# Mixed layers: part of the output projection is computed in sixteen groups between the steps of the latent attention

### What is the reference?

```python
mixed = jnp.concatenate([r_o * jax.nn.silu(rz), m_o * jax.nn.silu(mz),
                         g_o * jax.nn.silu(gz)], axis=-1)
x = x + gate[:, None, :] * (mixed @ w_out[l])
```

```python
sc = (jnp.einsum('bqhd,bkhd->bhqk', qn, k_nope)
      + jnp.einsum('bqhd,bkd->bhqk', qp, k_pe)).astype(jnp.float32) * scale
sc = jnp.where(mask, sc, -jnp.inf)      # mask: chunks of 64 up to the query's own
p = jax.nn.softmax(sc, axis=-1).astype(v.dtype)
return jnp.einsum('bhqk,bkhe->bqhe', p, v)
```

### What was edited?

For each panel the chunks are divided in two lists. `ahead` holds chunks 0, 1, 6, 7, for panels 4 and 5 also chunk 2, for panels 6 and 7 also chunks 2 and 3; `behind` holds the others. The products with the `ahead` chunks are made in sixteen groups (panel, half of the positions) from step 4 on, their matmuls spread over three places in each step. They collect in a PSUM bank of their own, which is obtained by cutting the attention's output `ov` from two buffers to one. For each group VectorE adds the sum, times the gate, to a half chunk of x (256 KB) that is loaded from DRAM and stored back; two such halves are in flight. After the steps the `behind` chunks are multiplied as before. The panels' weights are loaded and split twice, each time only the chunks wanted; the order of GpSimd's splits and gatings, and of SyncE's loads, changes with it.

```diff
--- before.py
+++ after.py
@@ -1821,7 +1821,8 @@
         nb = len(blocks)
         names = PANEL_SEMS + [
             "landed0", "landed1", "scores", "neg", "exp", "prob", "pt", "pts", "pv", "out", "link", "clear", "mask",
-            "z_in0", "z_in1", "gated", "o_hi", "o_lo", "s_hi", "s_lo", "x_sq", "acc"] + [f"x_ld{n}" for n in range(DK)]
+            "z_in0", "z_in1", "gated", "o_hi", "o_lo", "s_hi", "s_lo", "x_sq", "acc", "early_done", "early_added",
+            "early_x0", "early_x1", "early_st0", "early_st1"] + [f"x_ld{n}" for n in range(DK)]
         with stage(nc, tag, names) as (sems, sb, ps):
             q = self.xT[:, 0:4, :].rearrange("p (u m) s -> p u m s", u=2)
             k = self.xT[:, 4:8, :].rearrange("p (u m) s -> p u m s", u=2)
@@ -1834,12 +1835,42 @@
             st = sb("st", [P, 4, 4, 2])
             sc = ps("sc", [P, 2, S])
             pt = ps("pt", [P, S])
-            ov = ps("ov", [P, 2, HALF])
+            ov = ps("ov", [P, HALF])
+            early_sum = ps("early", [P, HALF])
+            early_x = sb("early_x", [P, 2, HALF])
             pn = Panels(nc, sems, sb, ps, self.ins["w_out"][layer], DK, DK, acc=sc)
             sq = pr[:, 0, 0, :]
             halves = [(u, 0, S) for u in range(units - 1)] + [(units - 1, HALF, S), (units - 1, 0, HALF)]
             done_at = [SB, 2 * SB, 3 * SB, 3 * SB + 4, 4 * SB]
             order = [0, 1, 6, 7, 2, 3, 4, 5]
+            ahead = [[0, 1, 6, 7]] * 4 + [[0, 1, 6, 7, 2]] * 2 + [[0, 1, 6, 7, 2, 3]] * 2
+            behind = [[kk for kk in order if kk not in ahead[p]] for p in range(DK)]
+            units_of = [3 * len(ahead[i // 2]) for i in range(2 * DK)]
+            ends = [sum(units_of[:i + 1]) for i in range(2 * DK)]
+            FROM = 4
+
+            begins = [3 * (FROM + (nb - FROM) * i // (2 * DK)) + 1 for i in range(2 * DK + 1)]
+
+            def early_cut(t, n=0):
+
+                at, done = 3 * t + n, 0
+                for i in range(2 * DK):
+                    done += units_of[i] * min(max(at - begins[i], 0), begins[i + 1] - begins[i]) // (begins[i + 1] - begins[i])
+                return done
+
+            def early_due(t):
+
+                return [i for i in range(2 * DK) if begins[i + 1] == 3 * t + 1]
+
+            def runs(chunks):
+
+                out = []
+                for kk in sorted(chunks):
+                    if out and out[-1][1] == kk:
+                        out[-1][1] = kk + 1
+                    else:
+                        out.append([kk, kk + 1])
+                return out
 
             def cut(b):
                 n = (b + 1) * P
@@ -1858,11 +1889,32 @@
                     def load(p):
                         turn, u = divmod(p, 2)
                         sync.wait_ge(sems[f"w_split{u}"], turn + 1)
-                        sync.dma_start(pn.raw[:, u, :, :].rearrange("p k n -> p (k n)"), self.ins["w_out"][layer, p])\
+                        sync.dma_start(pn.raw[:, u, :, :].rearrange("p k n -> p (k n)"), self.ins["w_out"][layer, p % DK])\
                             .then_inc(sems[f"w_landed{u}"], 16)
 
+                    def early_load(i):
+                        if i < 2 * DK:
+                            n, h = divmod(i, 2)
+                            if i >= 2:
+                                sync.wait_ge(sems[f"early_st{h}"], 16 * n)
+                            sync.dma_start(early_x[:, h, :], self.x_dram[n, :, h * HALF:(h + 1) * HALF])\
+                                .then_inc(sems[f"early_x{h}"], 16)
+
+                    def early_store(i):
+                        n, h = divmod(i, 2)
+                        sync.wait_ge(sems["early_added"], i + 1)
+                        sync.dma_start(self.x_dram[n, :, h * HALF:(h + 1) * HALF], early_x[:, h, :])\
+                            .then_inc(sems[f"early_st{h}"], 16)
+
+                    stored = 0
                     for u in range(units):
                         if u >= 2:
+                            while ends[stored] <= early_cut(SB * (u - 1) - 1):
+                                early_store(stored)
+                                early_load(stored + 2)
+                                if stored % 2 and 4 + stored // 2 < DK:
+                                    load(4 + stored // 2)
+                                stored += 1
                             sync.wait_ge(sems["scores"], 2 * SB * (u - 1))
                         landed = sems[f"landed{u % 2}"]
                         pair = lambda x: x[2 * u:2 * u + 2].rearrange("m d s -> d m s")
@@ -1874,11 +1926,22 @@
                         if u >= 2:
                             sync.wait_ge(sems["gated"], u - 1)
                         sync.dma_start(zg[:, u % 2, :], self.proj[P_GATES + u]).then_inc(sems[f"z_in{u % 2}"], 16)
-                        load(u)
+                        if u < 2:
+                            load(2 * u)
+                            load(2 * u + 1)
+                            early_load(u)
+                    while stored < 2 * DK:
+                        early_store(stored)
+                        early_load(stored + 2)
+                        if stored % 2:
+                            load(4 + stored // 2)
+                        stored += 1
                     sync.wait_ge(sems["scores"], 2 * nb)
+                    for h in range(2):
+                        sync.wait_ge(sems[f"early_st{h}"], 16 * DK)
                     for n in range(DK):
                         sync.dma_start(self.xT[:, n, :], self.x_dram[n]).then_inc(sems[f"x_ld{n}"], 16)
-                    for p in range(units, DK):
+                    for p in range(4 + DK, 2 * DK):
                         load(p)
 
                 @block.gpsimd
@@ -1890,12 +1953,19 @@
                     def weights(p):
                         turn, u = divmod(p, 2)
                         pool.wait_ge(sems[f"w_landed{u}"], 16 * turn + 16)
-                        if turn:
-                            pool.wait_ge(sems[f"panel_done{u}"], turn + 1)
-                        pool.tensor_copy(pn.hi[:, u, :, :], pn.raw[:, u, :, :]).then_inc(sems[f"w_hi{u}"], 1)
+                        if turn >= DK // 2 + 1:
+                            pool.wait_ge(sems[f"panel_done{u}"], turn - DK // 2 + 1)
+                        elif turn:
+                            pool.wait_ge(sems["early_done"], 2 * p - 2)
+                        parts = runs(ahead[p] if p < DK else behind[p - DK])
+                        for j, (a, b) in enumerate(parts):
+                            ins = pool.tensor_copy(pn.hi[:, u, a:b, :], pn.raw[:, u, a:b, :])
+                        ins.then_inc(sems[f"w_hi{u}"], 1)
                         pool.wait_ge(sems[f"w_hi{u}"], turn + 1)
-                        pool.tensor_tensor(pn.lo[:, u, :, :], pn.raw[:, u, :, :], pn.hi[:, u, :, :].bitcast(F32),
-                                           ALU.subtract).then_inc(sems[f"w_split{u}"], 1)
+                        for j, (a, b) in enumerate(parts):
+                            ins = pool.tensor_tensor(pn.lo[:, u, a:b, :], pn.raw[:, u, a:b, :],
+                                                     pn.hi[:, u, a:b, :].bitcast(F32), ALU.subtract)
+                        ins.then_inc(sems[f"w_split{u}"], 1)
 
                     for n in range(4):
                         src, kk = (o_ret, n) if n < 2 else (o_gla, n + 4)
@@ -1904,12 +1974,15 @@
                             .then_inc(sems["s_lo"], 1)
                     weights(0)
                     weights(1)
+                    weights_at = {0: (2, 3), 1: (4, 5), 2: (6, 7), 4: (8, 9)}
                     for i, (u, a, b) in enumerate(halves):
+                        for p in weights_at.get(i, ()):
+                            weights(p)
                         pool.wait_ge(sems["out"], done_at[i])
                         pool.wait_ge(sems[f"z_in{u % 2}"], 16 * (u // 2) + 16)
                         pool.tensor_tensor(o[:, u % 2, a:b], o[:, u % 2, a:b], zg[:, u % 2, a:b], ALU.mult)\
                             .then_inc(sems["gated"], 1)
-                    for p in range(2, DK):
+                    for p in range(10, 2 * DK):
                         weights(p)
 
                 @block.tensor
@@ -1948,21 +2021,33 @@
                             return
                         u, b = blocks[t]
                         pe.wait_ge(sems["pts"], 2 * t + 2)
-                        if t >= 2:
-                            pe.wait_ge(sems["out"], t - 1)
+                        if t:
+                            pe.wait_ge(sems["out"], t)
                         for j in range(b + 1):
                             for m in range(2):
                                 at = u * P + 64 * m
-                                last = pe.matmul(ov[64 * m:64 * m + 64, t % 2, 0:P], v[:, j, at:at + 64],
+                                last = pe.matmul(ov[64 * m:64 * m + 64, 0:P], v[:, j, at:at + 64],
```

(47 more changed lines are left out.)

### Where does the old version spend its time?

How to read it: one execution, slowest core, us unless ns; L and a number is a source line. 1 busy time by engine, 2 the same in 40 slices (tenths; PEclk the granted TensorE clock), 3 DMA queues, 4 the chain that set the end, 5 groups by cost and what they waited for, 6 DMA issues and landing times. The chain is left out here.

```text
span 3806.3 us, 44249 instructions
## 1 busy us (share of the span) xinstructions
PE 3589.7 (94%) x17776; PEld 2828.3 (74%) x17776; DVE 1630.1 (43%) x1906; ACT 1089.5 (29%) x1652; POOL 1157.8 (30%) x666
## 2 busy tenths in 40 slices
PE   7999988999999999999999999899979979998897
PEld 6777757888888888788888888787636768764566
DVE  4666654312121259642121113565546441374653
ACT  2454443101010116521010101215436311343540
POOL 2454511333333336533233323222202122230211
PEclk9999988999999999999999999999989989999998
DMA  4243312111111121211111111131042121212311
GB/s 159 95 141 131 120 70 81 46 50 50 44 50 50 61 83 48 86 50 45 50 50 46 48 50 44 50 128 58 31 127 56 61 100 39 75 37 78 99 62 61
DMA packets 80126, 267.21 MB, mean 70 GB/s; under 512 B 9424, under 2 KB 10608, under 8 KB 79984
## 3 DMA queue, kind: packets, MB, share of 16 engines
q1 hardware_dynamic: 54464, 191.30, 15.2%
q10 hardware_dynamic: 18608, 48.78, 3.8%
q0 software_dynamic: 6912, 25.17, 2.0%
HBM read 214.62 MB, written 46.40 MB: 69 GB/s over the span
## 5 line engine op out<-in xcount | busy, mean ns | idle before, releaser
L690 POOL CAST held_hi<-held_raw 128x1024 fp32r<-128x1024 f32 x158 | 175.4, 1110 | 1181.4 <-PE tk_acc L194 649.2
L194 PE MATMUL tk_acc<-tk_a_hi,held_hi 128*128 128x512 f32 x1280 | 396.1, 391 | 4.3 <-POOL held_lo L692 3.5
L194 PE MATMUL tk_acc<-tk_a_hi,held_lo 128*128 128x512 f32 x1280 | 394.8, 390 | 0.0
L194 PE MATMUL tk_acc<-tk_a_lo,held_hi 128*128 128x512 f32 x1280 | 394.8, 390 | 0.0
L194 PE MATMUL tk_acc<-tk_b_lo,held_hi 128*128 128x512 f32 x1280 | 394.1, 389 | 0.0
L194 PE MATMUL tk_acc<-tk_b_hi,held_hi 128*128 128x512 f32 x1280 | 394.1, 389 | 0.0
L194 PE MATMUL tk_acc<-tk_b_hi,held_lo 128*128 128x512 f32 x1280 | 394.0, 389 | 0.0
L692 POOL TENSOR_TENSOR held_lo<-held_raw,held_hi 128x1024 fp32r<-128x1024 f32 x158 | 385.6, 2441 | 12.7
L847 ACT ACTIVATE tk_sq<-tk_r 128x1024 f32<-128x1024 f32 x64 | 68.0, 1062 | 1067.0 <-DVE tk_r L976 1067.0
L951 DVE TENSOR_TENSOR xT<-tk_acc,xT 128x1024 f32<-128x1024 f32 x80 | 98.0, 1225 | 600.1 <-PE tk_acc L194 600.1
L194 PEld LDWEIGHTS tk_acc<-tk_a_hi,held_hi 128*128 128x128 f32 x1280 | 240.5, 188 | 56.4 <-POOL held_lo L692 5.2
(11 more groups left out here) (397 smaller groups left out, 6804.0 us busy)
## 6 DMA issues: line engine op xcount, KB each, us to landing
held_raw<-in_w_trunk SPq DMA_DIRECT2D x160, 512.0 KB, 3.2
da_w_mod<-in_ada_w POOLq DMA_DIRECT2D x48, 512.0 KB, 4.0
pj_w_raw<-in_w_in SPq DMA_DIRECT2D x44, 512.0 KB, 3.3
held_raw<-in_w_qkv SPq DMA_DIRECT2D x24, 512.0 KB, 3.7
x_dram<-xT ACTq DMA_DIRECT2D x24, 512.0 KB, 4.6
ma_w_raw<-in_w_out SPq DMA_DIRECT2D x16, 512.0 KB, 3.8
xT<-x_dram SPq DMA_DIRECT2D x16, 512.0 KB, 7.9
qk_dram<-xT ACTq DMA_DIRECT2D x26, 256.0 KB
```

Source lines behind the costliest of these rows:

```text
L194: last = pe.matmul(self.acc[:, u, s * HALF:(s + 1) * HALF], w[:, u, k, :], h[:, k, s * HALF:(s + 1) * HALF], start=(k == order[0] and part ...
L690: pool.tensor_copy(pn.hi[:, u, :, :], pn.raw[:, u, :, :]).then_inc(sems[f"w_hi{u}"], 1)
```

### How fast was the old version?

| | |
|---|---|
| median of three runs | 3806.87 us (3800.22 to 3807.17) |
| span of the profiled execution | 3806.3 us |
| TensorE busy | 3589.7 us (94%) |
| VectorE busy | 1630.1 us (43%) |
| GpSimd busy | 1157.8 us (30%) |
| ScalarE busy | 1089.5 us (29%) |

### What did the forecast say?

TensorE was taken as the engine closest to its limit in the attention. Per layer +53 - 18 + 20 - 51 = +4, with the clock +5, for two layers +10: about 3816 us, range 3783 to 3843.

### What happened to the run time?

| | median | range |
|---|---|---|
| before | 3806.88 us | 3800.22 to 3807.17 |
| changed | 3844.16 us | 3840.5 to 3850.02 |

The changed kernel is slower: ratio 1.01, 95% interval 1.0085 to 1.0116. The profiled execution of the changed kernel has a span of 3848.2 us at a mean granted clock of 0.964 (before 3806.3 us, 0.971).

A forecast was written before the change was run, and what follows sets the result against it.

The forecast's parts named there:

- The stops: Attention, each mixed layer: new waits of TensorE before group 4, behind group 8 and at step 4, together 20 us.
- the attention has little room: Attention steps: TensorE is already closest to its limit; gaps of 28 steps offer about 20 us per layer at most.
- 2 to 3 us at step 4: Start of the early groups: panel 0's weights are ready only after step 4 starts, costing 2 to 3 us.
- The chain of 12 us: Group 3's add waits for split, gating, store and reload, 12 us in all, of which TensorE stands 10.
- The product phase: Projection after the attention steps: falls from about 92 to 37 us, plus some 4; saved 51 per layer.
- The 4 us set aside: Product phase: some 4 us added for later x and weight loads and the adds of VectorE.
- less 18 of filled gaps: Attention: it grows by 53 us of moved matmuls per layer, but 18 us of these fill TensorE's existing gaps.
- with 1 us for the clock: Attention: the clock may fall in TensorE's long stops, priced at 1 us per layer.

### Why the direction was right and the size wrong

The prediction was 3816 us in a range of 3783 to 3843; measured were 3844.16 us. It forecast +10 us and it became +37. The main cause of the slowdown is that TensorE stands twice in each mixed layer, 11.4 and 5.8 us, for a half of x that is reloaded too late, and runs at half clock for 4 to 5 us behind each stop. The stops had been priced nearly right; what failed is how much the early matmuls win back in the attention's gaps, about 5 us in a layer and not 18, and what the clock costs, 4 and 6 us in the two layers and not 1. With the gates' loads alone moved from SyncE to ScalarE, which takes only these stops away, the kernel took 3802.2 us; with GpSimd's gating alone put before its splits it took 3805.4 us, against 3844.2.

**That the attention has little room: right.** The prediction said that TensorE is already almost full there, so that moving matmuls could win no more than about 20 us in a layer. With the long stops removed, the change is worth nothing measurable: ratio 0.9993 to the kernel before in both edits, intervals 0.9982 to 1.0005 and 0.9981 to 1.0006.

**The stops: right, as a mechanism and in size.** The chain was given as group 3, split, gating, SyncE, store, reload, add, with a stop of 10 us, the same behind group 8 with 7, and 2 to 3 us at step 4. The records show 11.4, 5.8 and 4.0: together 21.2. At the place of the last, TensorE waits 1.8 us for VectorE's normalising in the kernel before already, so that 19.4 us are new; predicted were 20. The chain of 12 us was 11.8 us long.

**The product phase: 3 us better than said.** It was to fall by 51 us; it fell by 54.7 and 53.4. The 4 us set aside for later loads and for VectorE's adds hardly showed: the 156 products that remain are 36.2 us of work at 0.232 us each, and the phase took 36.9. The moved work alone is 53 us; the rest fits the half clock over the change of stages in the kernel before, which cost its projection about 2.8 and 1.3 us in the two layers and does not occur in the changed kernel.

**First failed step: "less 18 of filled gaps".** The waits before the weight loads of the attention's own matmuls did fall by about that much: 43.8 us in the kernel before, and 26.7 with the early matmuls and no long stops. This is the list of the kernel before, first layer:

```profile
PEld ma_pt L1942 <- issue: 14.2, 45, 0.9
PEld ma_ov L1956 <- ACT ma_pts L2061: 12.5, 19, 1.1
PEld ma_sc L1930 <- issue: 6.1, 29, 0.2
PEld ma_ov L1956 <- issue: 6.0, 9, 0.9
PEld ma_pt L1942 <- DVE ma_pr L1997: 3.9, 12, 0.6
PEld ma_sc L1930 <- ACT ma_pr L2050: 1.1, 4, 0.4
```

But the early matmuls brought waits of their own before their weight loads, 10.5 us in 30 places with the long stops removed. By these lists the net was 7 us in the layer, and by the sum below, which counts TensorE's time and not its weight loads' waits, about 5. When all early matmuls of a step were made in one place, that new wait fell to 0.6 us, the others rose to 37.8, and the time stayed (3805.3 us): the weight loads waited 37 to 38 us in the layer either way. The prediction counted what is filled and not what a newly inserted group opens. That reading is from the lists; no run separates it from the short waits of early groups for VectorE's adds, 3.8 us in a layer.

**Second failed step: "with 1 us for the clock".** The clock is at half behind every stop, the one of 4.0 us included, and stayed there 4.6, 4.7 and 3.9 us from the restart: at half speed this loses about 6.6 us in the first layer. The kernel before loses some 2.5 us of its own in that attention (it is at half for 3.4 us behind its wait of 1.8, for 1.2 at the end, and 0.4 longer at the start), so the new loss is 4.1 us. In the second layer, where the clock of the kernel before doesn't fall in the middle, it is 6.4. The prediction noted that the clock may fall in the long stops and set in 1 us a layer for it. That this costs the kernel time of its own is borne out by the sum for the gates' loads on ScalarE: 21.3 us less attention in the first layer, 17.2 of them stops, the rest 4.1, where the records give 4.3 for the two restarts. Filling the stops with unused matmuls removed the half clock where it left no gap. With 98 and 48 of them, which outlasted the stops by 14.9 us, the attention of the first layer grew by only 12.8; with 46 and 22, which left gaps, the kernel's time stayed at 3843.7 us. So a gain in the kernel's time from the clock alone is not shown. The Trainium skill says in "TensorE: Matmul & The Clock Gate", section "HAM oscillation — how this bites in real kernels", that a wait for a DMA between two bursts of matmuls throttles the engine again, so that the next burst starts cold; the trace agrees, with a clock of 0.52 and 0.51 in the 5 us behind two such waits and 1.00 in the next 5.

**The sum once more:** in the first layer 228 moved matmuls at 0.232 us are +53, the stops +19.4, the clock +4.1; measured were +71.8, so about -5 is left for the filled gaps, the short waits of the early groups included. In the second layer it is 53, 19.4 and 6.4 against +73.5: again about -5. This term is a remainder and not read by itself. The projections gave 54.7 and 53.4 back, which makes +17.1 and +20.1. Of the 27 us by which the prediction fell short, the gaps make about 26 (13 in each layer) and the clock about 8; the stops give 1 back and the projection 6.

**The single output bank** was not priced. Alone, in the kernel before, it costs about 7 us (ratio 1.0019, 1.0008 to 1.0031); in the changed kernel TensorE waits 1.4 us in a layer for it, ahead of the first early group, and not behind.

### What carries over to other kernels?

When new loads and stores join a queue that waits in program order, follow each of them back through every wait ahead of it; here a load of gates that waited for another engine's late work held a store that had long been ready, and one change in either queue's order gave back about 40 us. Work moved into the gaps of a nearly full engine opens gaps of its own at its borders, so count both, and test the move with its stalls removed before tuning it. Price a stop of TensorE as its length plus the half clock behind it, less what the kernel before already loses at the same place.

### What did the runs show of the hardware?

- Stops of 4.0, 5.8 and 11.4 us were followed by 4.6, 3.9 and 4.7 us at a granted clock of 0.5; a longer stop did not mean a longer stretch. In one run a wait of 2.32 us behind 10.4 us of small matmuls was followed by 3.4 us at half clock as well, while a wait of 0.89 us was not.
- One and the same short wait can be followed by the half clock or not. The wait of 1.79 us in the kernel before was in the first layer (3.4 us at half) and not in the second; a wait of 1.7 us before an early group was not in the changed kernel, and was in the run with 98 unused matmuls (3.4 us). Over the change from attention to projection the kernel before fell to half for 6.8 us behind waits of at most 0.46 us.
- One float32 matmul of 128 columns took 0.223 us at full clock and leaves two records: 98 of them left 196 and took 21.8 us.
- Stores of 256 KB landed after a median of 2.1 us and reloads after 2.9; behind the gates' load of 512 KB issued just before it, the store held its reload back for 4.1 us.
